# Two transpose banks of PSUM lent to the projections of a hybrid decoder layer

**Profile.** How to read it: one execution, slowest core, us unless ns; L and a number is a source line. 1 busy time by engine, 2 the same in 40 slices (tenths; PEclk the granted TensorE clock), 3 DMA queues, 4 the chain that set the end, 5 groups by cost and what they waited for, 6 DMA issues and landing times.

```text
span 990.7 us, 11176 instructions; the slowest of 8 cores (972.3 to 990.7 us)
## 1 busy us (share of the span) xinstructions
PE 778.7 (79%) x4185; PEld 350.9 (35%) x4185; DVE 515.3 (52%) x966; ACT 427.7 (43%) x767; POOL 225.2 (23%) x268
## 2 busy tenths in 40 slices
PE   0277987888848997998669687778779399979987
PEld 0133433333313443333234233333334144433333
DVE  0156668877611323445364677787884123324454
ACT  0272666677401121333473656565653022223342
POOL 2243332323411222000145122221224112100000
PEclk9997999999978999999799889898989699999999
DMA  7927966555599778131436733444447996601322
GB/s 170 125 68 65 86 107 63 51 57 55 66 162 121 68 71 85 60 124 64 154 69 73 104 36 38 40 43 43 43 43 94 149 98 68 61 22 59 112 74 65
DMA packets 168129, 78.16 MB, mean 79 GB/s; under 512 B 153846, under 2 KB 156550, under 8 KB 168076
## 3 DMA queue, kind: packets, MB, share of 16 engines
q0 software_dynamic: 158928, 48.80, 48.2%
q1 hardware_dynamic: 9148, 28.65, 8.8%
HBM read 117.03 MB, written 9.19 MB: 127 GB/s over the span
## 4 chain that ended last, share of the span: by engine, by line
PE 48%; DVE 19%; ACT 15%; DMA 12%; POOL 3%; issue 2%; SPq 1%; ACTq 0%; DVEq 0%; POOLq 0%
PE psA L178 45%; DVE S L178 11%; ACT S L178 8%; DMA ring<-w_merge 7%; DVE R L178 4%; ACT R L178 3%; ACT L178 3%; PE psT L178 2%; DMA pb<-pin 2%; DVE ix_s L178 1%; SPq L156 1%; DMA S<-slru 1%; POOL smalls L178 1%; ACT junk L178 1%; DVE xn L178 1%
## 5 line engine op out<-in xcount | busy, mean ns | idle before, releaser
L178 PE MATMUL psA<-hT,ring 128*128 128x512 bf16 (+1 forms) x1920 | 384.3, 357 | 100.4 <-DVE S L178 58.8
L178 PEld LDWEIGHTS psA<-hT,ring 128*128 128x128 bf16 x1920 | 166.7, 101 | 308.2 <-DVE S L178 69.5
L178 ACT ACTIVATE S<-psA,hb 128x512 f32<-128x512 f32 (+1 forms) x160 | 92.4, 611 | 219.1 <-PE psA L178 219.1
L178 DVE SCALAR_TENSOR_TENSOR S<-S,psA 128x512 f32<-128x512 f32 (+1 forms) x120 | 70.3, 591 | 183.5 <-PE psA L178 180.8
L156 POOL DMA_DIRECT2D ring<-w_in x80 | 71.1, 895 | 186.2 <-PE psA L178 186.2
L178 ACT ACTIVATE S<-psA 128x512 f32<-128x512 f32 (+2 forms) x114 | 60.7, 542 | 120.1 <-PE psA L178 119.9
L178 POOL TENSOR_TENSOR smalls<-smalls,nhalf 128x1 f32<-128x1 f32 (+3 forms) x68 | 42.6, 627 | 266.9 <-DVE smalls L178 266.6
L178 DVE TENSOR_SCALAR smalls<-smalls 128x1 f32<-128x1 f32 (+3 forms) x68 | 10.9, 160 | 154.0 <-ACT junk L178 153.6
L178 ACT ACTIVATE junk<-psA 128x256 bf16<-128x256 f32 (+3 forms) x85 | 42.8, 508 | 88.3 <-PE psA L178 84.0
L178 DVE SCALAR_TENSOR_TENSOR S<-R,pv,S 128x512 f32<-128x512 f32 x96 | 72.0, 750 | 2.3
L178 PE MATMUL psA<-ring,hT 128*128 128x512 bf16 (+1 forms) x272 | 67.1, 403 | 5.6 <-DVE bslo L178 5.6
(11 more groups left out here) (115 smaller groups left out, 857.8 us busy)
## 6 DMA issues: line engine op xcount, KB each, us to landing
ring<-w_in POOLq DMA_DIRECT2D x80, 256.0 KB, 5.3
xt<-xin SPq DMA_DIRECT2D x32, 512.0 KB, 4.4
ring<-w_merge POOLq DMA_DIRECT2D x32, 256.0 KB, 5.3
yout<-S SPq DMA_DIRECT2D x16, 512.0 KB, 3.1
ring<-w_branch_sg POOLq DMA_DIRECT2D x16, 256.0 KB, 6.3
ring<-w_branch_lru POOLq DMA_DIRECT2D x16, 256.0 KB, 6.9
R<-w_out POOLq DMA_DIRECT2D x2, 2048.0 KB, 17.8
R<-w_ple_gate POOLq DMA_DIRECT2D x2, 2048.0 KB, 29.5
```

Of the source, the lines that this page charges most:

```text
L178: return self._t.note(f(*a, **k))
```

**Starting point.**

| what | value |
|---|---|
| time, median of 2 runs | 991.67 us (991.41 to 991.94) |
| profiled execution: its own time, span | 991.74 us, 990.7 us |
| spans of the 8 cores | 972.3 to 990.7 us |
| TensorE matmul busy | 778.7 us, 79% |
| VectorE busy | 515.3 us, 52% |
| ScalarE busy | 427.7 us, 43% |
| GpSimd busy | 225.2 us, 23% |
| TensorE matmul busy in the first pass's recurrent stage (110 to 267 us) | 132.92 of 157 us |
| the same in the second pass (540 to 757 us) | 169.73 of 217 us |

**Computes.**

```python
h = rms_norm(x, norm_pre)
u, v, g_sg, x_lru, g_lru = jnp.split(h @ w_in, ..., axis=-1)
z = rms_norm(v per head, sg_norm)
s = chunk_spatial_mix(z, sg_w, sg_b)
y_sg = u * s * jax.nn.silu(g_sg)
xc, new_conv = causal_conv(x_lru, conv_buf, conv_w, conv_b)
hseq, new_h = rg_lru(xc, h0, lru_wa, lru_ba, lru_wx, lru_bx, lru_lambda)
y_lru = hseq * jax.nn.silu(g_lru)
g_a, g_b = jnp.split(jax.nn.sigmoid(h @ w_merge + b_merge), 2, axis=-1)
merged = g_a * (y_sg @ w_branch_sg) + g_b * (y_lru @ w_branch_lru)
x = x + rms_norm(merged @ w_out, norm_post)
x = x + jax.nn.sigmoid(x @ w_ple_gate + b_ple_gate) * (p_l @ w_ple)
```

**Modification.** During the recurrent and gating stage and the merge stage the bank counter runs over eight: banks 6 and 7 are the two halves of `psT`, seen as 512 float32 numbers per partition. `PB` gives a bank's memory and `pk_` its key, and they replace `psA[:, b, ...]` and `ps/{b}` throughout the two stages. Ahead of the output stage the counter goes back to six, starting at bank 0.

```diff
-        st = dict(bank=0, pair=0, tb=0)
+        st = dict(bank=0, pair=0, tb=0, nbanks=6)
 
         def next_bank():
-            b = st["bank"]
-            st["bank"] = (b + 1) % 6
+            b = st["bank"] % st["nbanks"]
+            st["bank"] = (b + 1) % st["nbanks"]
             return b
+
+        def PB(b):
+            if b < 6:
+                return psA[:, b, :]
+            return psT[:, b - 6].rearrange("p k t -> p (k t)").bitcast(F32)
+
+        def pk_(b):
+            return f"ps/{b}" if b < 6 else f"psT/{b - 6}"
...
+            st["nbanks"] = 8
             T.alias("R2B", ["R2D"])
...
-                PE(proj(b1, n, sxl, hT, l0), r=[f"ring/{sxl}"] + hk(l0, n), w=[f"ps/{b1}"])
-                PE(proj(b2, n, sgl, hT, l0), r=[f"ring/{sgl}"] + hk(l0, n), w=[f"ps/{b2}"])
+                PE(proj(b1, n, sxl, hT, l0), r=[f"ring/{sxl}"] + hk(l0, n), w=[pk_(b1)])
+                PE(proj(b2, n, sgl, hT, l0), r=[f"ring/{sgl}"] + hk(l0, n), w=[pk_(b2)])
...
-                    ACT(lambda: act(out=xc, in_=psA[:, b1, 0:n], func=AF.Identity, scale=CW(3, c), bias=CB(c)), r=["pv"], w=[f"ps/{b1}", d["kx"]])
+                    ACT(lambda: act(out=xc, in_=PB(b1)[:, 0:n], func=AF.Identity, scale=CW(3, c), bias=CB(c)), r=["pv"], w=[pk_(b1), d["kx"]])
...
-                DVE(lambda: tt(out=pu, in0=pu, in1=psA[:, bu, 0:n], op=ALU.mult), w=[f"ps/{bu}", f"SB/pu{gp}"])
+                DVE(lambda: tt(out=pu, in0=pu, in1=PB(bu)[:, 0:n], op=ALU.mult), w=[pk_(bu), f"SB/pu{gp}"])
...
+            st["nbanks"] = 6
+            st["bank"] = 0
             T.alias("SD", ["SC"])
```

More of the change, by code:

```diff
@@ L461, in _f @@
                 for k in range(KC):
-                    i = mm(psA[:, bank, 0:n], lhsT=ring[:, slot, k, :], rhs=src[:, k, l0:l0 + n], start=(k == 0), stop=(k == KC - 1))
+                    i = mm(PB(bank)[:, 0:n], lhsT=ring[:, slot, k, :], rhs=src[:, k, l0:l0 + n], start=(k == 0), stop=(k == KC - 1))
                 return i
@@ L625, in b_s1 @@
                     prevk = [f"R2B/xl/{gi - 1}"] if gi > 0 else ["R2B/xl/h"]
-                    ACT(lambda: act(out=xlbuf[:, 3 + l0:3 + l0 + n], in_=psA[:, b1, 0:n], func=AF.Copy), w=[f"ps/{b1}", xlk])
-                    ACT(lambda: act(out=xc, in_=psA[:, b1, 0:n], func=AF.Identity, scale=CW(3, c), bias=CB(c)), r=["pv"], w=[f"ps/{b1}", d["kx"]])
+                    ACT(lambda: act(out=xlbuf[:, 3 + l0:3 + l0 + n], in_=PB(b1)[:, 0:n], func=AF.Copy), w=[pk_(b1), xlk])
+                    ACT(lambda: act(out=xc, in_=PB(b1)[:, 0:n], func=AF.Identity, scale=CW(3, c), bias=CB(c)), r=["pv"], w=[pk_(b1), d["kx"]])
                     srcs = [xlbuf[:, j + l0:j + l0 + n] for j in range(3)]
@@ L631, in b_s1 @@
                 else:
-                    ACT(lambda: act(out=xls[:, :, 3:7], in_=v3(psA[:, b1, 0:n]), func=AF.Copy), w=[f"ps/{b1}", "xls"])
-                    ACT(lambda: act(out=xc, in_=psA[:, b1, 0:n], func=AF.Identity, scale=CW(3, c), bias=CB(c)), r=["pv"], w=[f"ps/{b1}", d["kx"]])
+                    ACT(lambda: act(out=xls[:, :, 3:7], in_=v3(PB(b1)[:, 0:n]), func=AF.Copy), w=[pk_(b1), "xls"])
+                    ACT(lambda: act(out=xc, in_=PB(b1)[:, 0:n], func=AF.Identity, scale=CW(3, c), bias=CB(c)), r=["pv"], w=[pk_(b1), d["kx"]])
                     srcs = [xls[:, :, j:j + 4] for j in range(3)]
@@ L636, in b_s1 @@
                     ckeys = ["pv", "xls"]
-                ACT(lambda: act(out=tg, in_=psA[:, b2, 0:n], func=AF.Tanh, scale=0.5), w=[f"ps/{b2}", d["ktg"]])
-                DVE(lambda: stt(out=d["p"], in0=tg, scalar=1.0, in1=psA[:, b2, 0:n], op0=ALU.add, op1=ALU.mult), r=[d["ktg"]], w=[f"ps/{b2}", d["kp"]])
+                ACT(lambda: act(out=tg, in_=PB(b2)[:, 0:n], func=AF.Tanh, scale=0.5), w=[pk_(b2), d["ktg"]])
+                DVE(lambda: stt(out=d["p"], in0=tg, scalar=1.0, in1=PB(b2)[:, 0:n], op0=ALU.add, op1=ALU.mult), r=[d["ktg"]], w=[pk_(b2), d["kp"]])
                 for j in range(3):
@@ L658, in b_s2 @@
                 b3 = next_bank(); b4 = next_bank()
[L659 to L662, removed]
+                PE(lambda: mm(PB(b3)[:, 0:n], lhsT=wab[:, 0, c, :], rhs=xcb, start=True, stop=True), r=["wab", d["kxb"]], w=[pk_(b3)])
+                PE(lambda: mm(PB(b4)[:, 0:n], lhsT=wab[:, 1, c, :], rhs=xcb, start=True, stop=True), r=["wab", d["kxb"]], w=[pk_(b4)])
+                ACT(lambda: act(out=tr, in_=PB(b3)[:, 0:n], func=AF.Tanh, scale=0.5, bias=HBA(c)), r=["hb"], w=[pk_(b3), d["ktr"]])
+                ACT(lambda: act(out=ti, in_=PB(b4)[:, 0:n], func=AF.Tanh, scale=0.5, bias=HBX(c)), r=["hb"], w=[pk_(b4), d["kti"]])
                 ACT(lambda: act(out=d["a"], in_=v3(tr), func=AF.Exp, scale=SA(c), bias=SA(c)), r=["cct", d["ktr"]], w=[d["ka"]])
@@ L715, in a_item @@
                 bu = next_bank(); bg = next_bank(); bs = next_bank()
-                PE(proj(bu, n, su, hT, l0), r=[f"ring/{su}"] + hk(l0, n), w=[f"ps/{bu}"])
-                PE(proj(bg, n, sg_, hT, l0), r=[f"ring/{sg_}"] + hk(l0, n), w=[f"ps/{bg}"])
+                PE(proj(bu, n, su, hT, l0), r=[f"ring/{su}"] + hk(l0, n), w=[pk_(bu)])
+                PE(proj(bg, n, sg_, hT, l0), r=[f"ring/{sg_}"] + hk(l0, n), w=[pk_(bg)])
                 def _f():
@@ L720, in _f @@
                         for j in range(n // 128):
-                            mm(psA[:, bs, j * 128:(j + 1) * 128], lhsT=ones_b[0:2, :], rhs=bhi[0:2, h, :], start=(j == 0), stop=False, skip_group_check=True)
+                            mm(PB(bs)[:, j * 128:(j + 1) * 128], lhsT=ones_b[0:2, :], rhs=bhi[0:2, h, :], start=(j == 0), stop=False, skip_group_check=True)
                         for j in range(n // 128):
                             sj = (l0 + j * 128) // 128
-                            i = mm(psA[:, bs, j * 128:(j + 1) * 128], lhsT=zb[:, sj, c * 128:(c + 1) * 128], rhs=WT[:, h, :],
+                            i = mm(PB(bs)[:, j * 128:(j + 1) * 128], lhsT=zb[:, sj, c * 128:(c + 1) * 128], rhs=WT[:, h, :],
@@ L725, in _f @@
                                    start=False, stop=True, skip_group_check=True)
                     else:
-                        mm(psA[:, bs, 0:n], lhsT=ones_b[0:2, :], rhs=bshi[0:2, h, :], start=True, stop=False)
-                        i = mm(psA[:, bs, 0:n], lhsT=zb[0:64, 8, c * 128:(c + 1) * 128], rhs=WTs[:, h, :], start=False, stop=True)
+                        mm(PB(bs)[:, 0:n], lhsT=ones_b[0:2, :], rhs=bshi[0:2, h, :], start=True, stop=False)
+                        i = mm(PB(bs)[:, 0:n], lhsT=zb[0:64, 8, c * 128:(c + 1) * 128], rhs=WTs[:, h, :], start=False, stop=True)
@@ L729, in _f @@
                     return i
                 zkeys = [f"R1A/z{si}/{c // 4}" for si, (a, m) in enumerate(subt) if a < l0 + n and a + m > l0]
-                PE(_f, r=["ones_b", "bias", "bias2", "WT"] + (["WTs"] if kind == "s" else []) + zkeys, w=[f"ps/{bs}"])
+                PE(_f, r=["ones_b", "bias", "bias2", "WT"] + (["WTs"] if kind == "s" else []) + zkeys, w=[pk_(bs)])
                 sgt = S[:, 4608 + gp * 512:4608 + gp * 512 + n]
                 pu = S[:, 5632 + gp * 512:5632 + gp * 512 + n]
-                ACT(lambda: act(out=sgt, in_=psA[:, bg, 0:n], func=AF.Tanh, scale=0.5), w=[f"ps/{bg}", f"SB/sgt{gp}"])
@@ L735, in a_item @@
-                DVE(lambda: stt(out=pu, in0=sgt, scalar=1.0, in1=psA[:, bg, 0:n], op0=ALU.add, op1=ALU.mult), r=[f"SB/sgt{gp}"],
-                    w=[f"ps/{bg}", f"SB/pu{gp}"])
-                DVE(lambda: tt(out=pu, in0=pu, in1=psA[:, bu, 0:n], op=ALU.mult), w=[f"ps/{bu}", f"SB/pu{gp}"])
-                DVE(lambda: tt(out=ysg[:, c, l0:l0 + n], in0=pu, in1=psA[:, bs, 0:n], op=ALU.mult), r=[f"SB/pu{gp}"],
-                    w=[f"ps/{bs}", f"ysg/{c}/{gi}"])
+                ACT(lambda: act(out=sgt, in_=PB(bg)[:, 0:n], func=AF.Tanh, scale=0.5), w=[pk_(bg), f"SB/sgt{gp}"])
@@ L740, in a_item @@
+                DVE(lambda: stt(out=pu, in0=sgt, scalar=1.0, in1=PB(bg)[:, 0:n], op0=ALU.add, op1=ALU.mult), r=[f"SB/sgt{gp}"],
+                    w=[pk_(bg), f"SB/pu{gp}"])
+                DVE(lambda: tt(out=pu, in0=pu, in1=PB(bu)[:, 0:n], op=ALU.mult), w=[pk_(bu), f"SB/pu{gp}"])
+                DVE(lambda: tt(out=ysg[:, c, l0:l0 + n], in0=pu, in1=PB(bs)[:, 0:n], op=ALU.mult), r=[f"SB/pu{gp}"],
+                    w=[pk_(bs), f"ysg/{c}/{gi}"])
                 if gi == len(groups) - 1:
@@ L774, in c_gates @@
                     cinfo[gi] = (ba_, bb_)
-                    PE(proj(ba_, n, sma, hT, l0), r=[f"ring/{sma}"] + hk(l0, n), w=[f"ps/{ba_}"])
-                    PE(proj(bb_, n, smb, hT, l0), r=[f"ring/{smb}"] + hk(l0, n), w=[f"ps/{bb_}"])
+                    PE(proj(ba_, n, sma, hT, l0), r=[f"ring/{sma}"] + hk(l0, n), w=[pk_(ba_)])
+                    PE(proj(bb_, n, smb, hT, l0), r=[f"ring/{smb}"] + hk(l0, n), w=[pk_(bb_)])
                     ta = S[:, gp * 512:gp * 512 + n]
                     tb_ = S[:, 1024 + gp * 512:1024 + gp * 512 + n]
```

(12 more changed lines are left out.)

**Predicted.** The prediction took the loop of in-order VectorE and ScalarE's scaled copy as the bound behind TensorE's stops. Gains of 6.1 and 2.4 us, at most 8.5, less 2 gave 6.5 us saved: 985 us, range 978.5 to 991.5.

**After the run.** The edit saved 1.3% of the run time.

| | before | after |
|---|---|---|
| time, median | 991.67 us (6 runs, 989.81 to 993.09) | 978.74 us (7 runs, 977.62 to 980.59) |
| ratio after to before | | 0.9872, 95% interval 0.9858 to 0.9886 |
| spans of the cores in the profiled run | 972.3 to 990.7 us | 958.9 to 979.5 us |

The change saves 12.9 us, 1.3%. The page of the kernel after, slowest core (core 3): busy time and instructions of the engines (PE is TensorE, PEld its weight loads, DVE VectorE, ACT ScalarE, POOL GpSimd), TensorE's granted clock in 40 slices, and the chain that ended last by engine. The last line is the same chain on the page of the kernel before (core 1).

The account below looks back on a forecast made before the run.

Parts of the forecast that it names:

- The naive sum: Recurrent and gating stage, first pass: TensorE's stops should go, 16 items at 1.55 us, 24.8 us; not credited.
- First pass: 6.1 us forecast: ScalarE's scaled copy starts 0.76 us after VectorE's last product; gained once per channel chunk, 8 times, 6.1 us.
- the second pass, 2.4 us: Recurrent stage, second pass: the same gap before the scaled copy, 0.59 us in every other chunk, 4 times, 2.4 us.
- The deduction of 2 us: GpSimd's earlier product delays VectorE's by some 0.5 us, 8 times, 4 us; half taken as likely, 2 us back.
- the forecast's way to 996.5 us: GpSimd's product lands fully on VectorE's: up to 1.4 us wait against 0.76 won per chunk, second pass wins nothing.

**Why the prediction was nearly right, and where its sum was wrong.**

The forecast was 985 us, range 978.5 to 991.5. The measured 978.74 us lies 0.24 us inside the lower end, and the saving of 12.9 us is twice the 6.5 us of the forecast's sum. The mechanism named was the right one in the steady chunks; the sum had one term too small and one deduction that does not exist.

**The main cause.** The change took 12.9 us off 991.67 us because TensorE's results stopped being late in the recurrent and gating stage: with eight banks its stop for a VectorE product falls ahead of 8 matmuls instead of 24, so ScalarE has the gate products behind it 1.8 us after the start of the recurrence scan instead of 5.0 us. A chunk (128 channels, all groups of tokens) then falls to what VectorE and ScalarE need by themselves, 19.44 to 18.77 us in the first pass and some 25.5 to 25.15 us in the second. With eight banks in that stage alone the kernel took 978.53 us, so the gain is there. With eight banks and 4 of the 8 matmuls of one projection (u) left out the steady chunks stayed at 18.77 and 25.15 us: TensorE no longer sets them. With eight banks and one of VectorE's three convolution taps left out the first-pass chunk fell by 1.57 us, the taps of its two items in full, and the kernel took 943.18 us: VectorE does.

**The naive sum was rightly refused.** The forecast held that TensorE's stops should go, 16 of 1.55 us or 24.8 us in the first pass, and did not count them, because the loop of VectorE and ScalarE closes right behind. The trace after still has two stops in each chunk, of 0.88 and 1.56 us, where the one before has two of 1.55 us: they are shifted, and together shorter by the 0.67 us that the chunk lost, not gone, and their length was never the price. The fourth result of a turn takes the bank of the third result of the turn before, which the same VectorE product frees. So the forecast that the stops should go was wrong; its reason for not counting them was right.

The Trainium skill, Perfetto Trace Analysis, section Optimization Strategy, says that the same gap repeating on an engine can mean too little SBUF or PSUM for the next tile. This trace agrees that the repeated gap was a bank's, and shows that the gap's length isn't what more banks give back.

**First pass: 6.1 us forecast, 5.9 us measured, partly by luck.** The forecast took the 0.76 us by which ScalarE's scaled copy came after VectorE's last product, once per channel chunk, 8 times. A steady chunk lost 0.67 us. The rest came from the first chunk, which fell from 21.13 to 18.77 us on core 1. There TensorE ran at a granted clock of 0.50 for a while after a stop of 2.27 us, and its slow matmuls stood in the chain; cores whose clock held had 19.5 us, and on them the first pass gave 4.3 us (125.8 to 121.5). The forecast didn't look at this chunk.

**The step that failed most: the second pass, 2.4 us.** The forecast took 0.59 us in every other chunk, 4 times, and nothing else. From the first to the last scan that was near: 2.7 us in the median of the cores (3.5 us on core 1), about half of it in every other chunk, 25.8 to 25.15 us. What it left out is the first chunk. Behind ScalarE's wait for a DMA at the start of the stage it fell from 36.2 to 32.0 us, 4.2 us (on core 1 3.2 us, of which a longer DMA wait took back 0.8 us). There a stop of 3.55 us was followed by matmuls at a mean clock of 0.74 on core 1, and VectorE waited 2.46 us. Using one borrowed bank instead of two shows that this is a matter of what lies behind the stop: with seven banks the first pass kept its whole gain, this chunk only came down to 35.2 us, and the kernel took 982.60 us.

**The deduction of 2 us was wrong.** The forecast gave back 2 us because GpSimd's 2.35 us multiplication would start earlier, near 180.1, and hold up VectorE's last product of an item. But that multiplication reads what this product writes: after the change the product ends at 179.21 and the multiplication starts at 179.29. The two can't overlap, so neither the give-back nor the forecast's way to 996.5 us existed. The code would have told: the product writes the buffer `ix`, and the multiplication reads it.

**Lateness or stops?** On six banks, with 4 of the 8 matmuls of the u projection left out, the second-pass chunks reached the floor of 25.15 us on all cores after the first, and core 2 reached 18.77 us in the first pass too, although TensorE still stopped. That is the steady chunks' gain without banks, and shows that the lateness of TensorE's results costs and not the stop. But the kernel took 990.01 us: TensorE, with less to do, stopped for 1.75 to 2.25 us ahead of the scan instead of 1.55, and on six of the eight cores there were chunks of 20.3 us; on core 6 the clock fell behind this stop and 20 matmuls took 6.18 instead of 4.49 us. Where the clock fell behind the other stop, in the middle of a chunk, it cost nothing (core 2, chunks of 18.77 us). With eight banks the same cut lowered the clock as well (0.921 to 0.930 by core), without cost to the steady chunks. That the banks keep a fallen clock out of the chain is not shown by this: on core 1 it fell behind the middle stop, where it cost nothing on six banks either.

What stays open is how the 4.2 us of the second pass's first chunk split between the stop and the clock behind it. The clock is a large part: with the same stop of 3.55 us VectorE waited 2.46 us on a core with a mean clock of 0.74 and 4.03 us on one with 0.50. No core of the kernel before kept the full clock there.

**What to carry to other kernels.**

When an engine stops in a loop for a buffer, count what it still has to do behind the stop before the next engine gets its result. Then ask by how much this result comes later than the next engine could have used it. That lateness bounds the gain (here 0.76 us per chunk, of which 0.67 us came), and the length of the stop (1.55 us) doesn't. Count results per turn against buffers too: with seven results a turn, six banks put the stop on the second result, seven on the third and eight on the fourth. Look at the first turns by themselves, and before fearing a collision check whether one operation reads the other's output.

**What was not expected of the hardware.**

- With less work TensorE was slower on most cores. On six banks, half of one projection left out lengthened the stops from 1.55 to as much as 2.25 us; on core 6 the granted clock was 0.62 in the 2.53 us behind such a stop and 1.00 behind one of 0.73 us. Stops of the same 2.27 us were followed by 24 matmuls in 6.96 us on one core and 5.34 us on another.
- A product of 64 columns with both operands in SBUF took VectorE 0.22 us alone and 2.01 us when GpSimd's 2.35 us multiplication had begun 0.42 us before it. A product of 64 columns with one operand in PSUM, issued at 612.14 beside the same multiplication, took 0.22 us.
  The Trainium skill, SBUF — State Buffer, section SBUF: two separate sides, says that a VectorE operation with two SBUF inputs and a GpSimd operation that reads SBUF exclude each other for a whole instruction; the trace agrees, with 2.01 us beside 0.22 us.
